# Sample values spread by a shuffle, a closer unit pace, and earlier key transposes in a two-layer decoder step

**Trace summary.** The page is one execution under the profiler, slowest core; times in us unless marked ns, Lnnn a source line. Parts: engine busy times, 40 slices in busy tenths (PEclk is TensorE's granted clock), DMA queues, the critical chain, the costliest instruction groups (busy, mean ns, idle before and its releaser), DMA issues.

```text
span 1628.4 us, 28211 instructions; the slowest of 8 cores (1611.8 to 1628.4 us)
## 1 busy us (share of the span) xinstructions
PE 1562.4 (96%) x9774; PEld 892.9 (55%) x9774; DVE 764.2 (47%) x1517; ACT 672.4 (41%) x1234; POOL 363.6 (22%) x589
## 2 busy tenths in 40 slices
PE   5999999999999999999999979999899999999996
PEld 3666666655555664444454434465455546666664
DVE  4632223653746563544654623375664747322225
ACT  3410112257565834454554324436665473110122
POOL 5210000443515211110110000024423336001001
PEclk9999999999999999999999999999999999999998
DMA  9496856687796798799989987677935231213434
GB/s 219 155 197 149 179 135 140 104 147 144 157 161 131 175 228 276 208 227 201 234 268 265 227 243 239 218 160 145 188 73 101 53 85 55 100 54 96 67 53 105
DMA packets 89609, 259.07 MB, mean 159 GB/s; under 512 B 18144, under 2 KB 26592, under 8 KB 89456
## 3 DMA queue, kind: packets, MB, share of 16 engines
q0 software_dynamic: 32656, 114.57, 38.7%
q1 hardware_dynamic: 56816, 142.71, 29.2%
HBM read 254.88 MB, written 75.89 MB: 203 GB/s over the span
## 4 chain that ended last, share of the span: by engine, by line
PE 81%; DMA 7%; DVE 4%; issue 2%; ACT 2%; POOL 2%; SPq 0%; DVEq 0%; POOLq 0%; ACTq 0%
PE pm L498 69%; PE psU L498 6%; PE psS L498 5%; DMA nrs<-fb 2%; DMA hA<-sret 1%; PE pm L506 1%; DMA fb<-sret 1%; ACT on L515 1%; DMA npp<-U 1%; ACT U L515 1%; DVE U L522 1%; DMA fb<-xtok 1%; DMA snb<-U 1%; DVE rot L522 1%; POOL U L522 1%
## 5 line engine op out<-in xcount | busy, mean ns | idle before, releaser
L498 PE MATMUL pm<-xn,w 128*128 128x512 bf16 (+7 forms) x4432 | 784.3, 335 | 4.5 <-DVE rot L522 3.1
L498 PEld LDWEIGHTS pm<-xn,w 128*128 128x128 bf16 x4432 | 430.3, 98 | 327.1 <-issue 16.6
L498 PE MATMUL pm<-U,w 128*128 128x512 bf16 (+6 forms) x2326 | 403.6, 330 | 3.6 <-DVE hB L522 2.2
L498 PEld LDWEIGHTS pm<-U,w 128*128 128x128 bf16 x2326 | 224.9, 98 | 163.7 <-issue 8.5
L522 DVE TENSOR_TENSOR U<-pm,rot 128x512 bf16<-128x512 f32 (+6 forms) x208 | 122.4, 588 | 372.2 <-PE pm L498 359.0
L515 ACT ACTIVATE rot<-pm 128x512 bf16<-128x512 f32 (+6 forms) x190 | 98.6, 519 | 400.4 <-PE pm L498 400.4
L522 DVE TENSOR_TENSOR hB<-pm,hB 128x347 f32<-128x347 f32 (+4 forms) x146 | 77.1, 543 | 77.9 <-PE pm L498 77.3
L498 PE MATMUL pm<-w,xn 128*128 128x512 bf16 (+1 forms) x608 | 113.3, 346 | 0.0
L522 POOL TENSOR_TENSOR U<-rot 128x352 bf16<-128x352 f32 (+2 forms) x96 | 95.1, 1011 | 68.1 <-DVE rot L522 68.1
L522 DVE TENSOR_TENSOR hA<-pm,hA 128x512 f32<-128x512 f32 (+4 forms) x127 | 72.7, 581 | 74.7 <-PE pm L498 74.4
L522 DVE TENSOR_TENSOR rot<-pm,cs_sb 128x352 f32<-128x352 f32 (+2 forms) x164 | 76.5, 512 | 26.6 <-POOL U L522 13.7
(11 more groups left out here) (220 smaller groups left out, 1444.2 us busy)
## 6 DMA issues: line engine op xcount, KB each, us to landing
w<-c_gu POOLq DMA_DIRECT2D x54, 512.0 KB, 8.2
fb<-sret SPq DMA_DIRECT2D x38, 512.0 KB, 8.6
nrs<-fb SPq DMA_DIRECT2D x38, 512.0 KB, 8.2
w<-w_gu POOLq DMA_DIRECT2D x34, 512.0 KB, 8.7
c_gu<-w SPq DMA_DIRECT2D x22, 512.0 KB, 6.9
w<-w_d POOLq DMA_DIRECT2D x32, 352.0 KB, 5.1
w<-c_d POOLq DMA_DIRECT2D x32, 352.0 KB, 4.7
w<-w_qk POOLq DMA_DIRECT2D x16, 512.0 KB, 11.3
```

Of the source, the lines that this page charges most:

```text
L498: return P.op('pe', lambda h: h.matmul(out, lhsT=lhsT, rhs=rhs, start=start, stop=stop, skip_group_check=skip), ins=[lhsT, rhs], outs=[out ...
```

**Old kernel.**

| Before | value |
|---|---|
| profiled execution, slowest core | 1629.96 us, span 1628.4 us |
| spans of the 8 cores | 1611.8 to 1628.4 us |
| TensorE matmul busy | 1562.4 us (96%) |
| VectorE, ScalarE, GpSimd busy | 764.2 (47%), 672.4 (41%), 363.6 us (22%) |
| TensorE busy in 0 to 40 us / 1500 to 1629 us | 20.16 / 114.55 us |
| TensorE busy in 800 to 1000 / 1000 to 1150 us | 189.63 / 145.53 us |
| TensorE busy in 1150 to 1250 / 1250 to 1350 us | 94.25 / 96.14 us |
| TensorE busy in 900 to 1000 us, cores 0 to 5 | 96.43, 100.00, 89.79, 93.29, 90.40, 98.68 us |
| DMA share in 580 to 800 / 800 to 1000 / 940 to 960 us | 0.89 / 0.93 / 1.03 |
| value transfers | 24 of 256 KB and 4 of 512 KB; 8.3, 10.2, 6.5 us to landing by buffer |
| state loads into the first buffers | 38 of 512 KB, 8.6 us to landing |
| VectorE residual add of 128x512 (`hA<-pm,hA`) | 581 ns mean |
| longest TensorE wait in 1000 to 1150 us | 3.1 us, for the rotation (`rot`) on VectorE |
| TensorE wait for a key transpose (`snb<-U`) | 0.9 us, once |

**Reference program.**

```python
def ret_chunk(q, k, v, s0, log_g):
    # S_t = gamma * S_{t-1} + k_t^T v_t ;  o_t = q_t S_t
    ...
    s_new = (jnp.exp(c * log_g)[None, :, None, None].astype(s0.dtype) * s0
             + jnp.einsum('bjhd,bjhe->bhde', k * kdec[None, :, :, None], v).astype(s0.dtype))
    return o, s_new
# state_ret (1, 128, 4, 256, 512) float32: 16 samples x 4 heads per core
# prompt: 16 meta tokens, then chunks of 128 through the same recurrence
```

**Change tried.** Values now arrive as four copies, on partitions 0, 32, 64 and 96, and a VectorE `stream_shuffle` copies each to its 32 partitions. A task of its own (`v_spread`) puts the shuffle out when the model clock has passed the transfer by 5 us. Units are set off 7.0 us apart (6.1 at least, before 6.6), the late update is put out 4 us after its load instead of 8, and an update is put out only 0.3 us after its ScalarE products. The key transposes of half B are issued as soon as the key rotation of the query projection has covered 512 tokens, and, from the third head on, once the head before the last has ended. One value buffer is set to zero beforehand.

```diff
-            if hf:
-                xt = [[xpose_dma(kd(hf, h, t, 4)[:, :, c * 128:(c + 1) * 128], K[:, c, t * 128:t * 128 + 512], ('tk', c, t))
-                       for c in range(2)][-1] for t in (0, 4)]
+            while hf and (h, 4) not in xt:
+                yield 0.3
...
-                kdt[h, t] = xt[t // 4] if hf else None
+                kdt[h, t] = xt[h, t // 4 * 4] if hf else None
...
+        xt = {}
+
+        def kt_gen(h, t, x):
+
+            yield x
+            while h > 1 and prog['b', h - 2] < 8 or t and (h, 0) not in xt:
+                yield 0.3
+            xt[h, t] = [xpose_dma(kd(1, h, t, 4)[:, :, c * 128:(c + 1) * 128], K[:, c, t * 128:t * 128 + 512], ('tk', c, t))
+                        for c in range(2)][-1]
+
+        def keys(hf, h, wt, c0, n):
+            qk_one(wt, K, c0, n)
+            for t in (0, 4) if hf else ():
+                if c0 < t * 128 + 512 <= c0 + n:
+                    sd.add(kt_gen(h, t, rope[0]))
+
...
-                    one(wk[1], K, c0, n)
-                    one(wq[1], q, c0, n)
+                    keys(hf, h, wk[1], c0, n)
+                    qk_one(wq[1], q, c0, n)
...
+            def v_spread(b, p, v, x):
+
+                while handoff or not past(x, 5):
+                    yield 0.2
+                w = v.bitcast(F32)
+                loads['v', b, p] = P.op('dve', lambda h: h.stream_shuffle(out=w, in_=w, mask=[0] * 32), ins=[w], outs=[w])
+
             def v_load(b, p):
                 if b < nb1[0]:
-                    src = vscr[b:b + 1, 2 * p:2 * p + 2, :].rearrange("o a b -> o (a b)").to_broadcast([128, 1024])
-                    loads['v', b, p] = load(vA[p], src, ('vb', p), ins=['vscr%d' % h for h in (2 * p, 2 * p + 1)])
+                    vs, k = {p: vA[p]}, p
                 elif b < 16 and p == 1:
-                    src = vscr[b:b + 1, :, :].rearrange("o a b -> o (a b)").to_broadcast([128, 2048])
-                    loads['v', b, 0] = loads['v', b, 1] = load(vB[b % 2], src, ('vb', b % 2), ins=['vscr%d' % h for h in range(4)])
+                    vs, k = {i: vB[b % 2][:, 1024 * i:1024 * i + 1024] for i in range(2)}, b % 2
+                else:
+                    return
+                for i, v in vs.items():
+                    src = vscr[b:b + 1, 2 * i:2 * i + 2, :].rearrange("o a b -> o (a b)")
+                    x = P.dma('sp', [(v[32 * j:32 * j + 1, :], src) for j in range(4)], ins=['vscr%d' % h for h in range(2 * i, 2 * i + 2)],
+                              outs=[v], sem=('vb', k, i))
+                    sd.add(v_spread(b, i, v, x))
...
-                    while not past(loads['v', b, hd // 2], 4):
+                    while ('v', b, hd // 2) not in loads or not past(loads['v', b, hd // 2], 1.0):
                         yield 0.2
                     kv = kvB[u % 2] if late else psS[:].rearrange("p c e -> p (c e)")
                     vv = vB[b % 2][:, 512 * hd:512 * hd + 512] if late else vA[hd // 2][:, 512 * (hd % 2):512 * (hd % 2) + 512]
                     for c in range(2):
-                        act(kv[:, 512 * c:512 * c + 512], vv, ACT.Copy, scale=kS[:, hd, c, b:b + 1])
+                        xa = act(kv[:, 512 * c:512 * c + 512], vv, ACT.Copy, scale=kS[:, hd, c, b:b + 1])
                     if hd % 2 and b + 1 < nb1[0]:
                         v_load(b + 1, hd // 2)
                     if late and b > nb1[0] and hd == 0:
                         v_load(b + 1, 1)
-                    while handoff or out[0] < b or not past(loads[u], 8):
+                    while handoff or out[0] < b or not past(loads[u], 4 if late else 8) or not past(xa, 0.3):
                         yield 0.2
                     x = stto(s, s, gam[hd], kv, ALU.mult, ALU.add)
                     yield x
                     if b == nb1[0] - 1 and hd == 3:
                         v_load(b + 1, 1)
                         v_load(b + 2, 1)
-                    yield max(0.0, tu + 6.6 - P.free['pe'], t0 + 7.8 * (u + 1) - P.free['pe'])
+                    yield max(0.0, tu + 6.1 - P.free['pe'], t0 + 7.0 * (u + 1) - P.free['pe'])
...
+        P.op('pool', lambda h: h.memset(vbc[:], 0.0), outs=[vbc[:]])
```

More of the change, by code:

```diff
@@ L1192, in build_program, with qk_one @@
         rope = [None]
+        xt = {}
[10 more added lines that the diff above has]
+                    sd.add(kt_gen(h, t, rope[0]))
+        def qk_one(wt, dst, c0, n):
+            wv = wt[:].rearrange("p (k n) -> p k n", k=8)
+            need(c0, n)
+            pa = bank(True)
+            for k in range(8):
+                mm(pa[:, 0:n], wv[:, k, 0:128], xn[:, k, c0:c0 + n], k == 0, k == 7)
+            pb = bank()
+            for k in range(8):
+                mm(pb[:, 0:n], wv[:, k, 128:256], xn[:, k, c0:c0 + n], k == 0, k == 7)
+            co = cs[:, 0, c0:c0 + n]
+            si = cs[:, 1, c0:c0 + n]
+            r = [x[:, 0:n] for x in rot]
+            tt(r[0], pa[:, 0:n], co, ALU.mult)
+            tt(r[2], pa[:, 0:n], si, ALU.mult)
+            tt(r[1], pb[:, 0:n], si, ALU.mult)
+            tt(r[3], pb[:, 0:n], co, ALU.mult)
+            held.remove(pa)
+            tt(dst[:, 0, c0:c0 + n], r[0], r[1], ALU.subtract, 'pool')
+            rope[0] = tt(dst[:, 1, c0:c0 + n], r[2], r[3], ALU.add, 'pool')
+            sd.poll()
         def qk_proj(hf, h, blocks, outer):
@@ L1196, in qk_proj @@
             wq = wget()
[L1198 to L1217, removed]
             q = Q[h % 2]
```

**Outcome.** Change in run time: -0.78%.

The changed kernel takes 1610.73 us (median of nine executions, 1609.93 to 1613.03) against 1621.87 us before: 11.1 us less. The ratio of the times is 0.9922, with a 95% interval of 0.9903 to 0.9942. On another chip the changed kernel gave 0.9926 (0.9899 to 0.9953). Ratios use only the fast executions, those in which neither group of four cores was held at a lower clock; medians count all.

A forecast was written before the change was run, and what follows sets the result against it. TensorE sets the time, busy for 1562.4 of 1628.4 us; on the slowest core 4 us less from state-load stalls, 3 from the earlier end and 1 from the transposes give 1621.9 - 8 = 1614 us (1602 to 1628).

The forecast's parts named there:

- the main term: Sample units, slowest core: fewer VectorE stalls at late state loads, about 4 us less.
- the main stretch: Between 800 and 1000 us, where TensorE waits 8.0 us for a state cast and 2.2 us for a residual add.
- the mechanism: In-order VectorE stood 11.2 and 9.2 us before sample updates with state loads not landed, delaying the cast and add TensorE needs.
- The step that failed: Sample units: 11% fewer bytes and 10% closer pace keep load per microsecond about the same; stalls become fewer rather than vanish.
- The term for the earlier end: First heads of half B: units ending earlier free VectorE and ScalarE, where TensorE lost 3.1 us in one wait; 3 us less.
- The term for the transposes: Half B's earlier key transposes touch one TensorE wait of 0.9 us; 1 us less.
- The counter-scenario: Value transfers queue behind 512 KB states, VectorE stands before shuffles; five 5 us stalls, about 1645 us; slower by over 2%: 0.04.
- The shuffles: On VectorE, 47% busy: 32 pieces at 0.58 us, the time of a 128x512 residual add, an estimated 19 us.

**Why the prediction was right.**

The forecast was 1614 us, 8 us less, with stalls of VectorE at late state loads as the main term; measured were 1610.73 us, 11.1 us less. The direction, the main stretch and the mechanism held. One step was wrong, the terms look too small, and that their sum came so near is in part luck: put back one at a time, the three parts cost about 8, 6 and 3 us by the ratios, against 4, 3 and 1 us in the forecast (estimates, each uncertain by 5 to 6 us; by TensorE's idle time in the profiled executions they are 9.0, 6.4 and 3.8 us). They add up to more than the 11.1 us measured, as parts do whose gains overlap.

**Main cause.** The shuffled values took 8.1 MB of transfers per core out of a stretch in which the DMA engines were close to full, and loads then landed in time. A sample state is 512 KB to load and 512 KB to store; its values were another 128 KB because each value was broadcast to 128 partitions by transfer. With them the 16 DMA engines were busy for 0.90 to 0.93 of the time between 800 and 1000 us, and transfers came late: 512 KB state loads took 8.6 us to land, and VectorE, which executes in order, stood before updates whose state had not landed (15.3 us per core in the mean, up to 12.7 us at once). On the slowest core TensorE then waited 8.0 us for the cast of such a late state and 2.2 us for a residual add that VectorE did late, and was idle for 10.4 us in that stretch. Without those bytes the share is 0.77 to 0.83, state loads land in 6.8 us, the waits are 2.3 us per core, and TensorE is idle for 0.4 us on the slowest core. That is 9.9 of the 14.9 us by which the idle time of the slowest core fell between 580 and 1360 us; in the mean of the cores it is 4.2 of 9.9 us, and the rest lies mostly behind 1000 us, with the other two parts of the change.

Three runs show that the bytes make the transfers late. With as many bytes added back, which nothing waits for, the share is 0.90 to 0.93 again, state loads of the slowest core land in 9.5 us, and the kernel takes 1630.82 us against 1612.78 us of the changed kernel on the same chip; part of that loss goes through late small value copies, which the kernel before does not have. With the broadcast put back and the rest of the change kept, the waits were 21.1 us per core and the ratio to the kernel before 0.9972 (0.9939 to 1.0006) instead of 0.992 to 0.993. With the shuffled values alone the waits were 3.3 us per core, but the ratio was 0.9986: the bytes are needed for the gain and do not give it alone. Weights issued from another engine's queue land sooner as well, 6.1 instead of 8.2 us. The Trainium skill, "DMA: Bandwidth & Descriptors", section "Issuing engines are not separate DMA queues", says that transfers from all issuing engines run on the same 16 DMA engines and interleave; the weights' landing agrees.

Two things limit this account. The broadcast values were late themselves: ScalarE waited 12.6 us per core for them before, and on one core VectorE's longest stand (10.5 us) was for products from a late value. On the slowest core before, a state load ended both long waits; no run separates late states from late values. And with fewer bytes the waits are not always gone: with the transposes alone put back and 250.96 MB moved as in the changed kernel, VectorE waited 15.7 us per core for states, at most 4.9 us at once before 1100 us, and TensorE lost no more than 2.0 us on any core between 800 and 1000 us.

**The step that failed.** The forecast held that 11% fewer bytes per unit and a 10% closer pace leave the load per microsecond as it was, so that stalls become fewer but do not vanish. But the units before did not run at their pace either (8.4 us each by the forecast's own count, not 7.8), and 7.0 us was not reached: counted the same way they now come 7.7 us apart. The 48th unit is multiplied at 970.6 us with the pace set to 7.0 us and at 971.8 us with the shuffled values alone and 7.8 us. The saved bytes are therefore a net relief: between 800 and 1000 us the cores move 232 to 235 GB/s instead of 250 to 264, and the stalls all but vanish before 1100 us. The term was put at 4 us. In the mean of the cores 4.2 us of idle time between 800 and 1000 us went, on the slowest core 9.9 us, and taking the shuffled values away cost about 8 us.

**The term for the earlier end, 3 us.** The units end 43 us earlier (1121.2 against 1164.5 us on the slowest cores). Most of that is the shuffled values' doing, since with these alone they end at 1131.6 us. With pace and update distances put back the ratio was 0.9961, about 6 us more by the ratios, and idle time rose by 6.4 us per core. Only 1.4 us of that lies between 1100 and 1170 us, where the forecast saw it. On one core 5.2 us came in between 800 and 1100 us, 3.1 of them a wait for a normalized input that VectorE wrote late. So the term was too small and its reason holds for the smaller part. That the rest hangs on the place of the updates in VectorE's order is a reading, not shown.

**The term for the transposes, 1 us.** Waits of 0.8 to 1.8 us per core were there before. With the transposes put back, one of 3.2 us stood in the last head on the slowest core, idle time was 3.8 us per core above the changed kernel's, and the ratio was 0.9938 (0.9907 to 0.9968). That is 3 to 4 us by the trace, and not certain by the time alone.

**The parts need each other.** Shuffled values alone gave 0.9986 (0.9958 to 1.0014): late state loads were nearly gone, but a wait of 3.1 us for the normalized input and waits of 2.2 to 4.3 us for transposed keys now stood on every core, so that TensorE's idle time between 580 and 1360 us was 20.3 us in the mean, as before (19.7). With the other two parts 9.8 us are left.

**The counter-scenario.** The way to slower was that small value copies queue behind the states and VectorE stands before the shuffles (five stalls of 5 us; on 1621.9 us they make 1647, not the 1645 given). In the changed kernel these waits are 0.4 us per core. With the bytes added they are 20.8 us per core, up to 7.0 us at once on the slowest core. So the scenario is real, but at this size it was seen only with the crowded transfers that the change itself takes away.

**The shuffles.** 32 shuffles were estimated at 19 us of VectorE; they take 0.73 us each, 23 us in all, which is the rise from 764.2 to 786.8 us. What they cost the kernel was not separated: in the changed kernel TensorE was idle for 0.4 us between 800 and 1100 us on the slowest core, but with the shuffled values alone it had a wait of 3.1 us for VectorE that the kernel before does not have. The Trainium skill, "VectorE: DVE Perf Modes", section "The perf-mode tier table (the rule you actually need)", gives about 2400 ns for a shuffle of 2048 elements. An estimate from that page for 512 elements is 600 ns; the 725 ns measured are more, and the measurement decides.

**What stays open.** Pace, update distances and the wait of the update for its products were put back together, so which of them removes the idle time between 800 and 1100 us is not known. The end behind the last matmul varies from 8 to 15 us between cores and runs, with the landing of the last stores. The added bytes went to device memory, which may weigh otherwise than a write to the partitions.

**What to carry to other kernels.**

Before a pace is tightened, see whether the transfers or the pace set it: here the DMA share of the stretch and the landing times told more than the distance in the program. A broadcast by transfer moved its full size here (8.1 MB more per core); where the DMA engines are near saturation, a few rows and an on-chip copy can pay, here though VectorE was 23 us busier for it. A part that shows nothing alone may have its gain taken back by the next wait, so look at the idle time by stretch before it is dropped.

**What the runs showed that was not expected.**

Many short waits of VectorE cost TensorE nothing here: with up to 30.6 us of them on one core before 1100 us, the longest 4.7 us, TensorE was idle for 0.4 us between 800 and 1000 us. Before the change 23.9 us on one core, the longest 11.2 us, went with 10.4 us of idle TensorE. So the sum of the waits says little. The longest one says more, but does not decide alone: between 800 and 1000 us a core with a longest wait of 8.7 us lost 1.7 us (broadcast put back), and one with a longest wait of 5.5 us lost 8.7 us (bytes added).

The time is also steadier with fewer bytes. In the executions that the ratios count it ranges over 10 us before the change, 19 us with the broadcast put back and 11 us with the bytes added, but over 3 to 6 us in every kernel with the values shuffled and no bytes added.
